# A hybrid encoder layer: the sums for the last modulation pieces moved behind the conv part

## The edit

The gates get rows of their own (`gates`). The column sums go to columns of the PSUM half `ms` that the group products (`g_ready`) do not use. 24 pieces are summed in the conv part and 8 over the jobs k0, gate_c0, k1 and gate_c1; the list sets both their loads and their sums. The column sums, and the addition that needs all of them, come later. The size of a scratch area for dynamic DMA is set to 1,024.

```diff
-ADA_AFTER = {"conv1": 4, "conv2": 3, "conv3": 4, "conv4": 3, "conv5": 4, "conv6": 3, "conv7": 3, "C": 2, "conv8": 3, "conv9": 3}
+ADA_AFTER = {"conv1": 4, "conv2": 2, "conv3": 3, "conv4": 2, "conv5": 3, "conv6": 2, "conv7": 2, "C": 2, "conv8": 2, "conv9": 2,
+             "k0": 2, "gate_c0": 2, "k1": 2, "gate_c1": 2}
+        gates = sb("gates", [P, 3, T])
-        branch_gate = {"c": ring[:, 1], "b": ring[:, 2], "a": ring[:, 3]}
+        branch_gate = {"c": gates[:, 0], "b": gates[:, 1], "a": gates[:, 2]}
-        mix_columns = ms[:, MODS:MODS + 2 * KT]
+        mix_columns = ms[:, 3 * P:3 * P + 2 * KT]
+        mod_columns = ms[:, 2 * P:2 * P + MODS]
@@ ada_rest
-                ada_columns(n, ms[:, at:at + 4])
+                ada_columns(n, mod_columns[:, at:at + 4])
@@ TensorE, order of the column sums
             columns_job("conv2", whole, None, second_half)
-            ada_rest(0)
...
             columns_job("conv3", whole, None, second_half)
+            ada_rest(0)
...
             columns_job("conv4", whole)
-            ada_rest(1)
...
             columns_job("conv5", whole)
-            ada_rest(2)
+            ada_rest(1)
...
             columns_job("conv6", whole)
-            ada_rest(3)
+            ada_rest(2)
             state(3)
             columns_job("conv7", whole)
-            ada_rest(4)
+            ada_rest(3)
...
             columns_job("conv8", whole)
-            ada_rest(5)
+            ada_rest(4)
             state(5)
             columns_job("conv9", whole)
-            ada_rest(6)
...
-            ada_rest(7)
             rows_job("q", own_tokens)
             state(7)
+            ada_rest(5)
...
-            pe.wait_ge(S["mod_rest"], 1)
             pe.wait_ge(S["c_ready"], 2)
...
             rows_job("gate_c1", own_tokens)
             columns_job("k2", whole)
+            pe.wait_ge(S["m_ready"], GROUPS)
+            ada_rest(6)
             y_diagonal(1)
             y_state(1)
...
             columns_job("k3", whole)
+            ada_rest(7)
             sw_scores(0)
+            pe.wait_ge(S["mod_rest"], 1)
             sw_scores(1)
@@ ScalarE
-            act.wait_ge(S["ada_cols"], len(ADA_SUMS))
             gate("c", 0)
@@ VectorE: the addition to mod and a_mlp moved from ahead of mask_sums(0) to behind lo_to("k3")
             lo_to("k1")
+            ada_after("k0")
             gather_y(0)
+            ada_after("gate_c0")
             lo_to("k2")
+            ada_after("k1")
             gather_y(1)
+            ada_after("gate_c1")
             lo_to("gate_b0")
...
             lo_to("k3")
+            dve.wait_ge(S["ada_cols"], len(ADA_SUMS))
+            tt(mod[:, 2 * KT:MODS], mod_columns[:, 2 * KT:MODS], par[:, C_ADAB + 2 * KT:C_ADAB + MODS], ALU.add
+               ).then_inc(S["mod_rest"], 1)
...
             sw_soften(0)
@@ building
-    nc = bacc.Bacc("TRN2", target_bir_lowering=False, num_devices=CORES)
+    nc = bacc.Bacc("TRN2", target_bir_lowering=False, num_devices=CORES, dynamic_dma_scratch_size=1024)
```

More of the change, by code:

```diff
@@ L1483, in _ @@
                         ALU.mult))
[L1485 to L1489, removed]
             def mask_sums(g):
@@ L1560, in _ @@
             lo_to("k3")
+            dve.wait_ge(S["ada_cols"], len(ADA_SUMS))
+            tt(mod[:, 2 * KT:MODS], mod_columns[:, 2 * KT:MODS], par[:, C_ADAB + 2 * KT:C_ADAB + MODS], ALU.add
+               ).then_inc(S["mod_rest"], 1)
+            dve.wait_ge(S["mod_rest"], 1)
+            own.mark(stt(out=a_mlp[:], in0=mod[:, 32:40], scalar=1.0, in1=par[:, C_GMLP:C_GMLP + 8], op0=ALU.add, op1=ALU.mult))
             sw_soften(0)
```

## What the kernel has to compute

```python
mod = (c @ ada_w[l] + ada_b[l])[:, None, :]
shift_mix, scale_mix, gate_mix, shift_mlp, scale_mlp, gate_mlp = jnp.split(mod, 6, axis=-1)
h = rms_norm(x, norm_mix_g[l]) * (1.0 + scale_mix) + shift_mix
(da_q, da_k, da_v, sw_q, sw_k, sw_v,
 ssm_z, ssm_xbc, ssm_dt, gate_logits) = _split(h @ w_in[l], IN_SPLITS)
...
o_a = differential_attention(da_q, da_k, da_v, lam, da_subln_g[l], lam_init)
o_b = sliding_window_attention(sw_q, sw_k, sw_v, sw_sinks[l])
o_c = mamba2_ssd(ssm_z, ssm_xbc, ssm_dt, ssm_conv_w[l], ...)
g_a, g_b, g_c = jnp.split(jax.nn.sigmoid(gate_logits), N_BRANCHES, axis=-1)
merged = g_a * (o_a @ w_a) + g_b * (o_b @ w_b) + g_c * (o_c @ w_c)
x = x + gate_mix * (merged @ w_out[l])
h = rms_norm(x, norm_mlp_g[l]) * (1.0 + scale_mlp) + shift_mlp
x = x + gate_mlp * (jnp.square(jax.nn.relu(h @ w_mlp1[l])) @ w_mlp2[l])
...
return rms_norm(x, final_norm_g)
```

## The kernel as it stood

| what | before |
|---|---|
| time, median of 3 (lowest, highest) | 592.76 us (591.02, 606.41) |
| profiled execution: time, span of its slowest core | 590.36 us, 588.4 us |
| granted TensorE clock of the cores | 0.957 to 0.971 |
| PE busy | 512.6 us (87%) |
| DVE (VectorE) busy | 411.4 us (70%) |
| ACT (ScalarE) busy | 287.1 us (49%) |
| POOL (GpSimd) busy | 195.5 us (33%) |
| chain that ended last | PE 63%, DVE 24%, DMA 5%, ACT 3% |

### Profiler output for the unedited kernel

One profiled execution on the slowest core, in us unless ns is written; L12 is line 12 of the kernel. 1 busy time (PEld: TensorE's weight loads), 2 busy tenths in 40 slices (PEclk: granted clock), 3 DMA queues, 4 the chain that ended last, 5 costly groups with the idle time before them and its releaser, 6 DMA issues.

```text
span 588.4 us, 7084 instructions; the slowest of 8 cores (579.9 to 588.4 us)
## 1 busy us (share of the span) xinstructions
PE 512.6 (87%) x2738; PEld 419.3 (71%) x2738; DVE 411.4 (70%) x420; ACT 287.1 (49%) x374; POOL 195.5 (33%) x77
## 2 busy tenths in 40 slices
PE   0479959989999999499999999998977878888985
PEld 0467738868888988488888887776856657767764
DVE  1654567868796888933363634478599779999995
ACT  3432342352322326154536447367844577777762
POOL 0000060354271335810323004013573435546543
PEclk9989989979999999789999999999988989999998
DMA  7993174436666554503554214457699758889970
GB/s 232 334 316 115 39 254 175 152 135 226 238 204 226 179 181 152 202 9 128 188 166 140 89 35 146 142 161 266 188 307 334 236 213 269 262 319 308 311 258 36
DMA packets 32145, 115.79 MB, mean 197 GB/s; under 512 B 3568, under 2 KB 4080, under 8 KB 31984
## 3 DMA queue, kind: packets, MB, share of 16 engines
q1 hardware_dynamic: 31104, 111.93, 56.2%
q10 hardware_dynamic: 1008, 3.41, 1.7%
HBM read 114.80 MB, written 0.52 MB: 196 GB/s over the span
## 4 chain that ended last, share of the span: by engine, by line
PE 63%; DVE 24%; DMA 5%; ACT 3%; issue 2%; SPq 1%; POOL 1%; ACTq 0%; DVEq 0%
PE acc L397 24%; PE acc L416 16%; DVE w_lo L1254 10%; PE acc L730 7%; DMA area<-x_t 2%; DVE ring L1304 2%; PE st L497 2%; DVE ring L1301 2%; ACT w_hi L885 1%; DMA raw<-w_stream 1%; DMA ring<-ada_pieces 1%; PE st L440 1%; PE st L763 1%; DVE ring L1745 1%; PE tr L482 1%
## 5 line engine op out<-in xcount | busy, mean ns | idle before, releaser
L364 POOL TENSOR_TENSOR w_lo<-raw,w_hi 128x1024 fp32r<-128x1024 f32 x54 | 141.8, 2636 | 343.8 <-ACT w_hi L885 343.8
L885 ACT ACTIVATE w_hi<-raw 128x1024 fp32r<-128x1024 f32 x100 | 104.6, 1058 | 71.5 <-PE acc L416 31.2
L416 PE MATMUL acc<-w_hi,h_hi 128*128 128x512 f32 x256 | 106.3, 415 | 16.7 <-DVE w_lo L1254 10.4
L416 PE MATMUL acc<-w_hi,h_lo 128*128 128x512 f32 x256 | 102.1, 399 | 0.0
L416 PE MATMUL acc<-w_lo,h_hi 128*128 128x512 f32 x256 | 101.6, 397 | 0.0
L397 PE MATMUL acc<-h_hi,w_hi 128*128 128x512 f32 (+1 forms) x240 | 78.3, 403 | 10.2 <-DVE area L1373 6.7
L1254 DVE TENSOR_TENSOR w_lo<-raw,w_hi 128x1024 fp32r<-128x1024 f32 x46 | 72.6, 1600 | 19.3 <-ACT w_hi L885 19.1
L397 PE MATMUL acc<-h_lo,w_hi 128*128 128x512 f32 (+1 forms) x240 | 75.8, 393 | 0.0
L397 PE MATMUL acc<-h_hi,w_lo 128*128 128x512 f32 (+1 forms) x240 | 75.0, 389 | 0.0
L416 PEld LDWEIGHTS acc<-w_hi,h_hi 128*128 128x128 f32 x256 | 49.5, 193 | 33.6 <-issue 15.1
L397 PEld LDWEIGHTS acc<-h_hi,w_hi 128*128 128x128 f32 x240 | 44.6, 194 | 19.7 <-DVE area L1373 7.2
(11 more groups left out here) (280 smaller groups left out, 750.5 us busy)
## 6 DMA issues: line engine op xcount, KB each, us to landing
raw<-w_stream SPq DMA_DIRECT2D x100, 512.0 KB, 4.9
ring<-ada_pieces SPq DMA_DIRECT2D x32, 512.0 KB, 4.8
area<-w_stream SPq DMA_DIRECT2D x30, 512.0 KB, 6.2
maps<-w_stream SPq DMA_DIRECT2D x16, 512.0 KB, 5.6
area<-x_t SPq DMA_DIRECT2D x8, 512.0 KB, 12.1
ring<-mix_pieces SPq DMA_DIRECT2D x8, 512.0 KB, 13.9
swb<-w_stream SPq DMA_DIRECT2D x8, 512.0 KB, 6.9
raw<-mix_pieces SPq DMA_DIRECT2D x4, 512.0 KB, 13.3
```

Source lines behind the costliest of these rows:

```text
L364: pool.tensor_tensor(w_lo[:, n % SPLIT], raw_unit(n), w_hi[:, n % SPLIT].bitcast(F32), ALU.subtract).then_inc(S["lo_pool"], 1)
L416: mm = pe.matmul(result(name)[:, 0:HALF], tile_of(x, k), wt[:, n % SPLIT, w], start=i == 0 and kk == 0 and t == 0, stop=n == units[-1] and ...
L885: act.activation(w_hi[:, n % SPLIT], raw_unit(n), ACT.Copy).then_inc(S["hi_ready"], 1)
```

## A guess before measuring

TensorE sets the time around the change, but waits for VectorE just after the conv part. The sum was 592.8 - 10.9 - 1 + 4 + 0.5, giving 585.4 us, with a range of 579.5 to 591 us.

## Measured

Change in run time: -1.1%.

| what | before | after |
|---|---|---|
| time, median (lowest, highest), 4 runs each | 591.89 us (590.9, 606.41) | 584.12 us (583.14, 586.83) |
| profiled execution: time, span of its slowest core | 590.36 us, 588.4 us | 583.76 us, 581.7 us |
| granted TensorE clock of the cores | 0.957 to 0.971 | 0.935 to 0.980 |
| PE busy | 512.6 us (87%) | 510.1 us (88%) |
| DVE busy | 411.4 us (70%) | 416.9 us (72%) |

The ratio is 0.9887, with a 95% interval of 0.986 to 0.9914: 6.7 us less (5.1 to 8.3), faster by 1.1%. (Each comparison with the kernel before leaves out executions in which a die ran at a visibly lower clock.)

The account below looks back on a forecast made before the run.

Parts of the forecast that it names:

- the gain in the conv part: After conv2, fewer summed pieces may give back 1 us of ScalarE's wait.
- what the late pieces cost around k2: Between gather_y(0) and k2's weight split, two pieces' four VectorE operations cost 3 us, more under GpSimd's split; 4 us taken.
- The 8.7 us of the forecast: Ahead of job q, TensorE stands 8.7 us for VectorE's 32 pieces; the change takes this away.
- The forecast was 10.9 us: Behind the conv part, 8.7 us of standing and 2.2 us of slow matmuls go, 10.9 us together.
- 2.2 us of slow matmuls in q: In job q, 24 matmuls take 7.72 us against 5.49 us for such a job later; the 2.2 us go.
- GpSimd's splits would eat little of the gain: Around q and k0, seven splits over 19.46 us let q end near 246 us and eat little.
- no slack: Before k2, the split of its weights starts at 297.61 us and k2 at 300.05 us, leaving no room.
- The neutral terms: Moved column sums and transfers, claimed to be neutral, with no time given in the sum.
- the modulation's wait before the second window scores: Before the second half of the window scores, waiting for the modulation costs 0.5 us.
- The strongest way to a slower kernel: Pieces waiting for column sums hold back weights in the load queue, starving k2, k3, values: 597 us; slower by over 2%: 0.05.

## Looking back

### Why the prediction was right

The prediction was 585.4 us, with 579.5 to 591 as range; the kernel took 584.12 us. It said that the change takes a wait away behind the conv part and makes a smaller one before k2. Both waits are in the trace at the sizes given, but two terms of the sum were too small, with opposite signs: the gain in the conv part (1 us given, 4.2 us measured) and what the late pieces cost around k2 (4 us given, 5.7 us and 0.8 us of column sums measured). The forecast started from 592.8 us, the median of three runs before; with the fourth that is 591.89 us. So gains are compared: the sum of all terms was 7.4 us, and 7.6 us was measured up to the third attention-score job, 6.7 us of the kernel's time. That it came so near is in part luck: these errors cancel.

**The main cause of the measured gain.** Before the change TensorE stood 8.4 us ahead of job q (the projection of the queries) until VectorE had summed 32 pieces. (The 8.7 us of the forecast hold 0.3 us of idle time from elsewhere.) With 24 pieces asked for, and only behind q, it does not stand there at all. The stretch from the end of the projections swkv (the job before q) to the end of the key block k0 fell from 32.9 to 22.5 us, by 10.4 us. The forecast was 10.9 us. It counted 2.2 us of slow matmuls in q as won, and those did go, but it assumed that GpSimd's splits would eat little of the gain: q now waits 1.1 us for them inside, and took 7.0 us on every core after, against 7.1 to 8.6 us before (median 8.0). The column sums, which stood right behind the long wait at a granted clock of 0.50, won 0.9 us more. These three (8.5 us from job to job, 1.0 and 0.9 us) make up the 10.4 us. Three runs show what made the gain. With only the last column sums moved behind q in the old kernel, and all 32 pieces kept, the stretch fell by 6.1 us and the kernel took 589.6 us. With the column sums put back ahead of q in the changed kernel, the stretch was 25.9 us and the kernel took 590.2 us. With only the new rows and PSUM columns, and no sum moved, the kernel took 592.8 us: that part gives nothing.

**The wait before k2.** The late pieces stand ahead of the split of the weights of k2, the third key block. The prediction read from the rows of before that the split of k2's weights had no slack, since it starts at 297.61 us and k2 at 300.05 us. It gave 4 us for the two pieces put ahead of it. The wait was 3.8 us on all eight cores. What the 4 us left out is what followed: after this idle gap k2 itself took 12.5 to 13.9 us instead of 11.0 us. The granted clock was at its lower level (0.50, 1.2 GHz) for 2.8 to 5.9 us inside k2, and at its upper one (1.00, 2.4 GHz) in the rest, and on every core the excess is about half of the time at the lower level. The Trainium skill, page "TensorE: Matmul & The Clock Gate", Part 1, says that an idle array is gated to 1.2 GHz and a busy one is granted 2.4 GHz; the trace agrees, with these numbers. With the split of k2's weights put ahead of the two pieces, and nothing else changed, the stretch over k2 fell from 25.5 to 19.8 us, and the kernel took 581.05 us. So the wait and the slow matmuls behind it took back 5.7 us of the gain, where the prediction had 4.

**The conv part.** The prediction gave 1 us for fewer pieces after conv2. From the sum of dt (a group of matmuls inside conv2) to the end of the sixth state product (behind conv8) the median fell from 118.5 to 114.3 us, by 4.2 us. 0.8 us of it is a group of column sums that went elsewhere. The rest follows the list of pieces and not chance: two other kernels with the old list gave 118.0 and 118.7 us, two with the new list 114.4 and 115.4 us. TensorE's wait ahead of its third turn (the transposes just ahead of conv4), 1.3 to 2.9 us before, fell to at most 0.4 us; with three pieces after conv2 again it was 1.7 to 2.0 us on seven cores, the median of the whole stretch was 116.2 us, and the kernel took 587.2 us. The slow conv4 behind that wait (up to 13.2 us, 11.2 us after) and small waits for column sums went as well. That run did not bring them back, so which of the moved pieces took them away stays open. The step that failed here is size: the prediction saw ScalarE's wait and not what it set off.

**Contention.** The sums behind conv9 took 2.7 to 2.8 us an operation before and after, with GpSimd splitting all the while, and such an operation takes 0.75 us where GpSimd is idle. In the four operations ahead of k2's split one started inside a split on GpSimd and took 2.68 us, the other three 0.75 us, 4.9 us together. The prediction gave them 3 us "and more where GpSimd's split falls on them", and that is what happened. The Trainium skill, page "GPSIMD Engine Reference", section "Specifications", says that GpSimd shares its SBUF interfaces with VectorE and contends with VectorE instructions that have two SBUF inputs; the trace agrees, with these numbers.

**The neutral terms.** The column sums moved to k0, k2 and k3 cost 0.8 to 0.9 us each where they stand now, and the modulation's wait before the second window scores does not show: that stretch grew from 19.1 to 20.0 us, which is its column sums. 0.5 us was given for it. From the third attention-score job to the end the median is 197.0 us before and 198.1 us after, so nearly all that was won ahead of it arrived at the end. Four of the cores after had a granted clock of 0.81 in their last 98 to 100 us and took 197.6 to 199.4 us there, the other four 196.2 to 199.2 us; the kernel with only new rows also gave 198.1 us, so this 1.1 us is not shown to be the change's.

**The other side.** The strongest way to a slower kernel was that pieces waiting for column sums hold back the weights in the one load queue. The queue did wait (on the core shown it issued the loads of two pieces over 11.38 us, from 287.46 us), but no wait of TensorE in the key blocks went with it: with k2's split put ahead of the two pieces, which leaves the queue's program as it was, there was no gap.

The balance, in medians over the cores from the sum of dt to the third attention-score job: 298.1 us before, 290.5 us after, 7.6 us less. The conv part gave 4.2 us and the stretch behind it 10.4 us plus 0.4 us ahead of it; k2 took 6.5 us and k3 0.9 us. That is 7.6 us.

### What to carry to other kernels

When work moves to an engine with room, look at what stands right behind the place where it lands. VectorE had plenty of idle time in the key blocks, but the next instruction in its order was a split that TensorE needed 2.4 us after its start, and one line that put this split first was worth 5.7 us in its stretch. A wait on TensorE can cost more than itself: the 3.8 us ahead of k2 and the 2.9 us ahead of q slowed the matmuls behind them on all eight cores (k2 by 1.5 to 2.9 us), while waits as long ahead of conv4 did so on some cores only. So add the slow matmuls as a range. And when an engine waits both for how much is asked and for where it is asked for, change one at a time before giving the gain to either, as here they overlap (6.1 us by the place alone, 7.0 us by the count alone, 10.4 us together).

### What the runs showed of the hardware

One VectorE operation on two SBUF tensors gets through for each split on GpSimd. In the timeline of the kernel after, ahead of k2 (start us, us), the operation that starts half a microsecond into a split ends half a microsecond behind it:

```profile
279.67 2.65 POOL L367 TENSOR_TENSOR w_lo<-raw,w_hi 128x1024 fp32r<-128x1024 f32 x1 [9.08 <-ACT w_hi L889]
...
280.19 2.67 DVE L1304 SCALAR_TENSOR_TENSOR ring<-ring,par 128x512 f32<-128x512 f32 x1
```

Operations on `ring` with one tensor fare alike: 0.48 us alone, 2.4 to 2.7 us when they start inside a split (17 of them over the cores of the kernel before). Behind the one shown the next took 0.75 us again, and so did the one ahead of it (279.34 us, L1307), which was already under way when the split began. Where the splits follow each other (seven in 19.46 us, 2.78 us each, behind conv9 in the kernel before), every such operation of VectorE on `ring` took 2.64 to 2.84 us: in these rows the price goes by the number of operations, one split each, and a 128x512 operation paid about as much as a split of 128x1024 lasts.

After a TensorE gap of 3.8 us k2 took 12.5 to 13.9 us, where it takes 11.0 us without the gap, so the price behind the same gap was 1.5 to 2.9 us from core to core. The granted clock was 0.50 for 3.4 us of it on the cores that took 12.7 to 12.8 us and for 5.9 us on the one that took 13.9 us: the excess is about half of that time. A gap of 2.9 us made q 7.3 us on five cores and 8.0 to 8.1 us on three, where such a job takes 5.7 us at a clock of 1.00 throughout. A gap of that length did not always cost something: in the run with only the last column sums moved, six cores stood 2.8 to 2.9 us ahead of conv4, and it took 11.2 us behind it on three of them and 11.8 to 13.2 us on the others. Gaps of 1.7 to 2.0 us left conv4 at 11.2 us on five of seven cores and made it 12.2 us on two.
